# First output projection of a two-layer transformer kernel reads the convolution's columns in phase order; the copies into natural order are left out

### What does this kernel compute?

```python
def _mixer_out(cols, k, v, rope, w_uq, ..., w_out):
    q = _mla_queries(cols[..., OFF_CQ:OFF_CKV], w_uq, q_lat_g, q_norm_g, rope)
    attn = _attend(q, k, v)                                            # 512 columns
    conv = _conformer_conv(cols[..., OFF_CONV:OFF_FOUR], conv_w, ...)  # 256 columns
    four = _fourier_mix(cols[..., OFF_FOUR:IN_COLS])                   # 256 columns
    return jnp.concatenate([attn, conv, four], axis=-1) @ w_out

def _conformer_conv(u, conv_w, conv_b, ln_g, ln_b):
    a, g = jnp.split(u, 2, axis=-1)
    y = a * jax.nn.sigmoid(g)
    y = lax.conv_general_dilated(y, conv_w[:, None, :], window_strides=(1,),
                                 padding=[(CONV_PAD, CONV_PAD)], ...) + conv_b   # width 31
    return jax.nn.silu(_layernorm(y, ln_g, ln_b))
```

### Which lines change?

The product with the convolution's rows of `w_out` reads `mixd` as it lies, phase by phase, and the matmul's output access pattern writes the phases to every eighth column of the PSUM bank. The copies from `mixd` to natural order, on ScalarE and on VectorE, are gone, with their semaphores. The Fourier columns have a tensor of their own, `mixf`; their two matmuls of a group come first, for the first six groups ahead of the wait for `mixd`. The layer norm's output `og` lies over its own input `ycv`, and `mixd` moves to where `mixcf` began. So three waits change: the stores into `mixd` no longer wait for the sine transform; GpSimd starts the `w_mla` loads when the first eight stores have landed, where before it waited for the eighth `og`; and VectorE clears `wqr` when all stores have landed.

```diff
+    def four_part(l, si, m, g):
+        (src, tb0, t0s, n, j) = blocks(l)[si]
+        c0 = tb0 + t0s
+        if g >= 6:
+            pe.wait_ge(S["rc"], l, g - 6)
+        for kk in range(2):
+            mm(ps[:, g % 6, 0:n], K.w_out[:, 2 + kk, m * 128:(m + 1) * 128], K.mixf[:, kk, c0:c0 + n], kk == 0, False)
+
+    def conv_part(l, si, m, g):
+        (src, tb0, t0s, n, j) = blocks(l)[si]
+        m0 = CW - CTX // CP if j else t0s // CP
+        o = ps[:, g % 6, 0:n].rearrange("p (m q) -> p q m", q=CP)
+        for kk in range(2):
+            i = mm(o, K.w_out[:, kk, m * 128:(m + 1) * 128], K.mixd[:, kk, :, m0:m0 + n // CP], False, kk == 1)
+        i.then_inc(*S["opc"].tick(l, g))
...
         pe.wait_ge(S["w_out"], l)
-        pe.wait_ge(S["cna"], l, 1)
-        pe.wait_ge(S["cnd"], l)
         pe.wait_ge(S["fm2"], l, 1, 1)
         pe.wait_ge(S["fq1"], l, 1, 1)
         if not last:
             pe.wait_ge(S["fxm"], l, 1)
         N = prep_count(l)
         g = 0
+        for m in range(6):
+            four_part(l, 0, m, m)
+        pe.wait_ge(S["mxd0"], l, 7)
+        pe.wait_ge(S["mxd1"], l, 7)
         for si in range(4 if last else 5):
             for m in range(8):
-                out_group(l, "c", K.w_out, K.mixcf, si, m, 6, g)
+                if g >= 6:
+                    four_part(l, si, m, g)
+                conv_part(l, si, m, g)
                 if g < N:
                     unit(l, 0, g)
...
-        for kc in range(2):
-            ac.wait_ge(S["mxd%d" % kc], l, 7)
-            a, b = (0, 256) if kc == 0 else (0, 96)
-            copy(K.mixcf[:, kc, 8 * a:8 * b].rearrange("p (m q) -> p m q", q=CP), K.mixd[:, kc, :, a:b].rearrange("p q m -> p m q")).then_inc(*S["cna"].tick(l, kc))
...
-        for kc in range(2):
-            ve.wait_ge(S["mxd%d" % kc], l, 7)
-            if not last:
-                i = copy(mixcf[:, kc, SEQ:TT].rearrange("p (m q) -> p m q", q=CP), K.mixd[:, kc, :, CW - 32:CW].rearrange("p q m -> p m q"))
-            if kc == 1:
-                i = copy(mixcf[:, 1, 768:SEQ].rearrange("p (m q) -> p m q", q=CP), K.mixd[:, 1, :, 96:256].rearrange("p q m -> p m q"))
-        i.then_inc(*S["cnd"].tick(l))
...
-        ve.wait_ge(S["cm"], l, CG - 1)
+        ve.wait_ge(S["mxd1"], l, 7)
         v.memset(K.wqr[:, :, :, 0:64], 0.0)
         ve.wait_ge(S["w_mla"], l, 4)
...
         ve.wait_ge(S["krf"], l, 4)
-        ve.wait_ge(S["cna"], l, 1)
-        ve.wait_ge(S["cnd"], l)
...
-        po.wait_ge(S["cm"], l, 7)
+        po.wait_ge(S["mxd0"], l, 7)
         with nc.allow_non_contiguous_dma(reason="mla weight split"):
             p.dma_start(out=K.wq[:, :, :], in_=K.w_uq_d[l].rearrange("(k p) c -> p k c", p=128)).then_inc(*S["w_mla"].tick(l, 0, by=16))
...
-        sp.wait_ge(S["fs"], l, 1, 1)
         for g in range(CG):
             kc, a = g // 8, g % 8 * 16
             sp.wait_ge(S["cm"], l, g)
...
-    K.mixd = at(F + 40960, "mixd", [128, 2, CP, CW], BF16)
...
-    K.mixcf = at(F + 58624, "mixcf", [128, 4, TT], BF16)
+    K.mixd = at(F + 58624, "mixd", [128, 2, CP, CW], BF16)
+    K.mixf = at(F + 67904, "mixf", [128, 2, TT], BF16)
...
-    K.og = [at(F + (58624 + 608 * g if g < 15 else 87616), "og%d" % g, [128, CW], BF16) for g in range(CG)]
+    ogt = [at(F + a, "og%d" % i, [128, 4, 2 * CW], BF16) for i, a in enumerate((88512, 93152, 112896, 117536))]
+    K.og = [ogt[g // 4][:, g % 4, 0:CW] for g in range(CG)]
```

More of the change, by code:

```diff
@@ L1086, in act_program @@
                 ac.wait_ge(S["fx"], l, c)
-                copy(K.mixcf[:, 2 + c, SEQ:SEQ + 256], ps[:, 5 + c, 0:256], 1.0 / np.sqrt(CTX * 64.0)).then_inc(*S["fxm"].tick(l, c))
+                copy(K.mixf[:, c, SEQ:SEQ + 256], ps[:, 5 + c, 0:256], 1.0 / np.sqrt(CTX * 64.0)).then_inc(*S["fxm"].tick(l, c))
         N = prep_count(l)
@@ L1465, in dve_program @@
         stt(var, ps[:, 7, 0:nw], 1.0 / 256, var, ALU.mult, ALU.subtract).then_inc(*S["cvr"].tick(l))
-        mixcf = K.mixcf
+        mixf = K.mixf
         def centre(a):
@@ L1488, in dve_program @@
         ve.wait_ge(S["fqc"], l)
-        tt(mixcf[:, 2:4, SEQ // 4:SEQ // 4 + 1], K.fsp[:, 0:2].unsqueeze(2), K.fsp[:, 2:4].unsqueeze(2), ALU.add)
-        tt(mixcf[:, 2:4, 3 * SEQ // 4:3 * SEQ // 4 + 1], K.fsp[:, 0:2].unsqueeze(2), K.fsp[:, 2:4].unsqueeze(2), ALU.subtract)
+        tt(mixf[:, 0:2, SEQ // 4:SEQ // 4 + 1], K.fsp[:, 0:2].unsqueeze(2), K.fsp[:, 2:4].unsqueeze(2), ALU.add)
+        tt(mixf[:, 0:2, 3 * SEQ // 4:3 * SEQ // 4 + 1], K.fsp[:, 0:2].unsqueeze(2), K.fsp[:, 2:4].unsqueeze(2), ALU.subtract)
         for sb in range(2):
@@ L1496, in dve_program @@
                 ve.wait_ge(S["fq1"], l, sb, c)
-                up = mixcf[:, 2 + c, sb * (SEQ // 2):sb * (SEQ // 2) + 512]
-                dn = mixcf[:, 2 + c, (2 - sb) * (SEQ // 2) - 511:(2 - sb) * (SEQ // 2)][:, ::-1]
+                up = mixf[:, c, sb * (SEQ // 2):sb * (SEQ // 2) + 512]
+                dn = mixf[:, c, (2 - sb) * (SEQ // 2) - 511:(2 - sb) * (SEQ // 2)][:, ::-1]
                 tt(up, q[:, :], ps[:, bp, :], ALU.add)
                 stt(dn, q[:, 1:512], -1.0, ps[:, bp, 1:512], ALU.mult, ALU.add).then_inc(*S["fm2"].tick(l, sb, c))
-        for kc in range(2):
-            ve.wait_ge(S["mxd%d" % kc], l, 7)
-            if not last:
-                i = copy(mixcf[:, kc, SEQ:TT].rearrange("p (m q) -> p m q", q=CP), K.mixd[:, kc, :, CW - 32:CW].rearrange("p q m -> p m q"))
-            if kc == 1:
-                i = copy(mixcf[:, 1, 768:SEQ].rearrange("p (m q) -> p m q", q=CP), K.mixd[:, 1, :, 96:256].rearrange("p q m -> p m q"))
-        i.then_inc(*S["cnd"].tick(l))
         wq4 = K.wq[:, :, :].rearrange("p k (h c) -> p k h c", h=8)
-        ve.wait_ge(S["cm"], l, CG - 1)
+        ve.wait_ge(S["mxd1"], l, 7)
         v.memset(K.wqr[:, :, :, 0:64], 0.0)
@@ L2190, in setup @@
     K.wc = at(F + 120896, "wc", [128, CG, CD, CP], BF16)
-    K.var = at(F + 85248, "var", [128, CW], F32)
-    K.mu = at(F + 86432, "mu", [128, CW], F32)
-    K.og = [at(F + (58624 + 608 * g if g < 15 else 87616), "og%d" % g, [128, CW], BF16) for g in range(CG)]
+    K.var = at(F + 85312, "var", [128, CW], F32)
+    K.mu = at(F + 86496, "mu", [128, CW], F32)
+    ogt = [at(F + a, "og%d" % i, [128, 4, 2 * CW], BF16) for i, a in enumerate((88512, 93152, 112896, 117536))]
+    K.og = [ogt[g // 4][:, g % 4, 0:CW] for g in range(CG)]
     K.fsp = at(F + 122176, "fsp", [128, 4], F32)
@@ L2197, in setup @@
     K.a1k = at(F + 112384, "a1k", [1, 256], BF16)
-    K.qs = [at(F + 77056 + 2048 * i, "qs%d" % i, [128, 512], F32) for i in range(4)]
+    K.qs = [at(F + 77120 + 2048 * i, "qs%d" % i, [128, 512], F32) for i in range(4)]
     K.wq = at(F + 89344, "wq", [128, 3, 768], BF16)
@@ L2206, in setup @@
     K.kf = [at(F + 36864 + 4608 * i, "kf%d" % i, [96, TT], BF16) for i in range(2)]
-    K.va = [at(F + 77056 + 4608 * i, "va%d" % i, [128, 18, 128], BF16) for i in range(2)]
+    K.va = [at(F + 77120 + 4608 * i, "va%d" % i, [128, 18, 128], BF16) for i in range(2)]
     K.tset = [dict(sq=at(F + 98048 + 6144 * i, "tsq%d" % i, [96, 512], BF16), sk=at(F + 99072 + 6144 * i, "tsk%d" % i, [64, 512], BF16),
@@ L2210, in setup @@
     K.pt = [at(F + 110336 + 2048 * i, "pt%d" % i, [128, 1024], BF16) for i in range(3)]
-    K.oe = [at(F + a, "oe%d" % i, [128, 512], F32) for i, a in enumerate((46080, 48128, 86272))]
+    K.oe = [at(F + a, "oe%d" % i, [128, 512], F32) for i, a in enumerate((46080, 48128, 86336))]
     K.rec = at(F + 121600, "rec", [128, 256], F32)
```

### What does the profiler show before the change?

How to read it: one execution, slowest core, us unless ns; L and a number is a source line. 1 busy time by engine, 2 the same in 40 slices (tenths; PEclk the granted TensorE clock), 3 DMA queues, 4 the chain that set the end, 5 groups by cost and what they waited for, 6 DMA issues and landing times.

```text
span 3471.6 us, 67502 instructions; the slowest of 8 cores (3437.2 to 3471.6 us)
## 1 busy us (share of the span) xinstructions
PE 3023.2 (87%) x25821; PEld 1825.0 (53%) x25821; DVE 1581.4 (46%) x2822; ACT 1328.4 (38%) x1877; POOL 535.1 (15%) x547
## 2 busy tenths in 40 slices
PE   3987888887799999888888888299899999999899
PEld 2553333332355554343333333278787877778787
DVE  1667677765444344668677755222222221222121
ACT  2564788883511111454888864111111111111111
POOL 0001010100000000001101003422222222222221
PEclk9899999998999999999999989599999999999999
DMA  9349999895289998735999992614853446263511
GB/s 219 51 91 113 109 109 108 93 111 91 37 120 148 153 141 132 96 62 89 107 107 108 112 122 108 257 50 115 320 187 84 130 126 181 70 229 83 172 26 23
DMA packets 232378, 415.60 MB, mean 120 GB/s; under 512 B 46752, under 2 KB 171424, under 8 KB 223776
## 3 DMA queue, kind: packets, MB, share of 16 engines
q0 software_dynamic: 199536, 343.87, 61.0%
q1 hardware_dynamic: 32528, 67.41, 6.0%
HBM read 1105.17 MB, written 187.20 MB: 372 GB/s over the span
## 4 chain that ended last, share of the span: by engine, by line
PE 62%; DMA 12%; DVE 9%; issue 8%; ACT 7%; POOL 1%; SPq 1%; DVEq 0%; ACTq 0%; POOLq 0%
PE psall L296 62%; DMA wb_s<-wsc,wix 6%; ACT pt L867 4%; DMA adab<-ada_w 2%; DVE rec L1592 2%; DMA xin<-x 2%; DVE t L1207 1%; DVE oe L1210 1%; POOL hs L1936 1%; DVE xT L1207 1%; ACT tsq L867 1%; ACT L867 1%; DVE kf L1210 1%; DMA mixd<-og 0%; SPq L2014 0%
## 5 line engine op out<-in xcount | busy, mean ns | idle before, releaser
L296 PE MATMUL psall<-hTt,wb_s 128*128 128x128 bf16 x13728 | 818.9, 221 | 49.8 <-DMA wb_s<-wsc,wix 48.8
L296 PEld LDWEIGHTS psall<-hTt,wb_s 128*128 128x128 bf16 x13728 | 797.4, 99 | 100.7 <-issue 59.8
L867 ACT ACTIVATE pt<-psall,rk 128x1024 bf16<-128x1024 f32 (+1 forms) x592 | 621.3, 1092 | 130.8 <-PE psall L296 128.6
L1199 DVE TENSOR_TENSOR aT<-sg,psall 128x512 bf16<-128x512 f32 x234 | 150.5, 643 | 912.4 <-PE psall L296 906.2
L867 ACT ACTIVATE sg<-psall 128x512 f32<-128x512 f32 x234 | 131.4, 562 | 921.1 <-PE psall L296 919.6
L296 PE MATMUL psall<-wb_s,aT 128*128 128x512 bf16 x1716 | 408.4, 379 | 0.0
L296 PE MATMUL psall<-pt,va 128*128 128x512 bf16 x1168 | 362.1, 388 | 53.1 <-DVE oe L1210 52.7
L296 PE MATMUL psall<-qf,kf 96*128 96x512 bf16 x1168 | 358.6, 387 | 21.2 <-ACT pt L867 15.8
L296 PE MATMUL psall<-hT,wr_s 128*128 128x512 bf16 (+1 forms) x1760 | 359.1, 364 | 10.4 <-ACT hT L867 10.0
L1948 POOL DMA_INDIRECT wb_s<-wsc,wix x195 | 194.5, 998 | 755.6 <-PE psall L296 697.0
L296 PEld LDWEIGHTS psall<-hT,wr_s 128*128 128x128 bf16 x1760 | 173.9, 99 | 185.6 <-issue 20.5
(11 more groups left out here) (261 smaller groups left out, 2895.5 us busy)
## 6 DMA issues: line engine op xcount, KB each, us to landing
wsc<-moe_w_gate POOLq DMA_DIRECT2D x40, 1024.0 KB, 34.4
wsc<-moe_w_up POOLq DMA_DIRECT2D x40, 1024.0 KB, 41.4
wsc<-moe_w_down POOLq DMA_DIRECT2D x40, 1024.0 KB, 50.2
wb_s<-wsc SPq DMA_DIRECT2D x5, 3072.0 KB, 14.2
adab<-ada_w POOLq DMA_DIRECT2D x8, 1536.0 KB, 40.6
hs<-zt SPq DMA_DIRECT2D x13, 780.0 KB, 17.8
hld_s<-hs SPq DMA_DIRECT2D x39, 260.0 KB, 3.3
xin<-x SPq DMA_DIRECT2D x16, 512.0 KB, 15.3
```

What stands on the lines that cost most here:

```text
L296: return nc.tensor.matmul(o, lhsT=w, rhs=x, start=start, stop=stop)
L867: return nc.scalar.activation(out=o, in_=x, func=f, scale=scale, bias=bias)
L1199: return v.tensor_tensor(out=o, in0=a, in1=b, op=op)
```

### How fast was the old version?

| | us |
|---|---|
| median of 3 executions | 3466.05 (3463.92 to 3714.89) |
| profiled execution, its own time | 3472.62 |
| its span, slowest core (core 1) | 3471.6 |
| spans of the eight cores | 3437.2 to 3471.6 |
| TensorE busy | 3023.2 (87%) |
| VectorE busy | 1581.4 (46%) |
| ScalarE busy | 1328.4 (38%) |
| GpSimd busy | 535.1 (15%) |

### What was expected?

VectorE and TensorE, both nearly full after the wait, were taken to bound the phase; TensorE's head start and lighter load left about 1 to 4 us a layer, 2 to 8 in two, so 3461 us, range 3445 to 3475.

### Faster or slower?

Change in run time: +0.59%.

| | before | after |
|---|---|---|
| median of 18 executions, us | 3472.39 | 3488.82 |
| ratio of the undisturbed executions, 95% interval | 1 | 1.0059 (1.0037 to 1.0081) |
| profiled execution, span of the slowest core | 3471.6 | 3488.2 |
| mean of the eight cores' spans | 3454.3 | 3473.9 |
| TensorE busy, slowest core | 3023.2 | 3075.2 |

The change makes the kernel 0.6% slower, about 20 us. In some executions the cores of one die ran at a lower granted clock; the two medians contain them, while the ratio and the whole times of the experiments leave them out.

The account below looks back on a forecast made before the run.

Parts of the forecast that it names:

- The slow case: First output projections, both layers: writing every eighth PSUM column halves the rate, 144 matmuls add 30 us, kernel about 3495 us.
- The head start: Wait before the projection: TensorE resumes 2.2 us sooner a layer; 12 early Fourier matmuls, up to 5 us, yield perhaps 1 to 2.
- The weights behind it: Head preparation: loads start at 269 to 271, land near 285 to 287, hiding removed copies; first residual add at 287.5 to 289.5.
- the last stores: Stores into the phase-ordered tensor, layer 0: they land a few us sooner, at 277 to 280.

### Why was the prediction wrong?

The prediction was 3461 us, a small gain, with 3445 to 3475 as its range. The kernel became 0.6% slower (ratio 1.0059, 1.0037 to 1.0081), with a median of 3488.82 us.

**The cause.** The matmuls of the convolution's rows now write every eighth fp32 column of their PSUM bank, and such a matmul of 512 columns holds TensorE 0.405 us instead of 0.215 at full clock. There are 144 of them in the two layers (16 of these on 256 columns). With this one property put back to a contiguous write, all else of the change kept, the convolution and projection of both layers took 197.0 us, against 198.3 in the kernel before and 213.7 in the changed one. With this one property put into the kernel before, they took 219.6 us, 21.3 more. The Trainium skill has the rule on its page "Advanced Engine Details and Errata", section "PSUM Cachelines": the lines are 8 bytes, two fp32 values, and "Every two consecutive elements should be contiguous for best throughput". The traces agree: a write to every second column took 0.405 us a matmul, as every eighth did, and pairs of neighbours eight columns apart ran at the contiguous rate (0.22 us a matmul).

**The step that failed.** The cost of the changed matmuls was put at nothing without a reason. The sum priced a matmul at the rate of the rows before the change, where every output was contiguous, and took the new output pattern as free. The slow case was named, at 0.21 us for each of 144 matmuls, 30 us, ending at 3495 us; its size was nearly right per matmul (0.19 measured), but it was left outside the range as a tail. No row of the kernel before showed a strided write to PSUM, so no row spoke for "free" either. An unmeasured unit price times a known count was the largest term in the whole sum, and belonged in the centre of it or in the range.

**How much of it shows.** 0.19 us times 144 is about 27 us of TensorE's time; with the 16 matmuls of 256 columns at half of that, an estimate, it is about 26. The projection grew by 12.2 + 9.8 = 22 us. Between 300 and 340 us TensorE had been busy 35.95 of 40 us and VectorE 35.40, so the first part of a slower TensorE went into slack. After the change TensorE was busy 40.00 of 40 us, and VectorE's residual adds waited for it 5.7 us in layer 0, where before they had waited 0.2. TensorE became the only bound there.

**The head start.** Right in kind: without the copies to natural order the first matmul on the convolution's columns came 3.3 us earlier in each layer (2.1 and 2.9 in the run with the contiguous write), and 12 matmuls of the first six groups' Fourier halves were done before it. They took 2.75 us together, at a granted clock of 1.00; the forecast had them cold, at 0.47 us each, which it called up to 5 us and which is 5.6.

**The weights behind it.** Right in kind: it was said that the head preparation's weights, now loaded only after the first eight stores have landed, would hide the removed copies. The loads began at 270.62 (forecast 269 to 271, before 265.81), the rearrangement of the weights began at 285.21 when the last one had landed (forecast 285 to 287), and VectorE's first residual add came at 287.87 us (forecast 287.5 to 289.5, before 288.23). From the start of the convolution, as the mean of eight cores, that first add came 0.9 us earlier than before. Some of the fit is luck in the sizes: the loads began 4.8 us later, but the last took about 11 us to land where the forecast had 13. In the run with the contiguous write the whole rest of the change was worth 1.3 us, under the 2 to 8 us that the prediction gave it, and this is too little to be told from nothing: single cores differ by more in the same stretch. One piece was off: the last stores were to land at 277 to 280, and TensorE was released by them at 282.20 and VectorE at 282.51. The 16 of them took as long to issue as before (13.0 us, before 13.7), and the weight loads now ran beside the second eight; whether these held them up was not tried.

**What lies outside.** The mean of the eight cores' spans grew by 19.6 us in the profiled executions. Of these, 15.4 are in the changed stretch and 6.0 in layer 0's dense feed-forward, where no instruction changed; the other stages give back about 2. Two of eight cores took 623.0 and 624.8 us in that feed-forward with a granted clock of 0.93 and 0.92; the other six took 601.1 to 601.4 with 0.97. Whether the change has any part in that was not tried. The kernel with the contiguous write had slow cores there too (611.4 to 628.1 us), and so had the kernel before with the strided write alone (609.5 to 614.6). So the cause is shown for the 15.4 us of the stretch, and not for the rest: with the contiguous write the stretch fell back to the time of the kernel before, but the whole kernel did not (3508.21 and 3497.98 us, beside 3482.43 and 3473.14 of the kernel before in the same session).

### What carries over to other kernels?

A layout change that moves a permutation from a copy into a matmul's access pattern pays for it on TensorE, in each matmul that uses it: before counting the copies saved, take the price of one matmul with the new pattern, times their number. Here a copy of 1.5 us at the end of a wait, once in each layer, was traded for 0.19 us on 144 matmuls. If the order must change at the matmul, keep at least two neighbouring fp32 columns together on the output and long runs on the read side; and see what else waited beside the copy, since a weight load that starts later can hide the whole gain.

### What did the runs show of the hardware that was not expected?

A matmul's write to PSUM costs the same at every second and at every eighth column: 0.405 us for 512 columns against 0.215 contiguous, and pairs eight columns apart cost nothing extra (0.44 us for two matmuls, beside 0.43). The strided price doubled with the lower clock: in the changed kernel a pair of matmuls took 0.81 us at a granted clock of 1.00 and 1.62 us at 0.50 (core 3, from 287.55 to 289.17). The Trainium skill's page "PSUM — Partial Sum Buffer", section "Specifications (TRN2)", says that any non-contiguous pattern slows matmuls; measured, pairs with gaps did not, and the measurement decides.

The moving operand has a price of its own: bf16 elements read one by one, 580 bytes apart, took 0.85 us for 512 columns at full clock, four times the contiguous read, while runs of 64 took 0.225. This price hardly depends on the clock: a pair took 1.70 us at a granted clock of 1.00 and 1.73 us at 0.50. In that kernel TensorE was shown busy 80.00 of 80 us (300 to 380 us, core 0), and the clock granted to it was yet only 0.78 there; in the changed kernel it was 1.00 between 300 and 340 us. The Trainium skill's page "Advanced Engine Details and Errata", section "SBUF Cachelines", says that two accesses to a line of 16 bytes are needed to hide the memory's latency, and that each access to a different line is penalised; the fourfold time agrees in direction.
